# Two more weight slots, four slots opened at other points, and a smaller descriptor scratch in a decoder layer with 16 experts

**Profiler page.** How to read it: one execution, slowest core, us unless ns; L and a number is a source line. 1 busy time by engine, 2 the same in 40 slices (tenths; PEclk the granted TensorE clock), 3 DMA queues, 4 the chain that set the end, 5 groups by cost and what they waited for, 6 DMA issues and landing times.

```text
span 1073.6 us, 13742 instructions
## 1 busy us (share of the span) xinstructions
PE 997.0 (93%) x5384; PEld 611.9 (57%) x5384; DVE 516.2 (48%) x878; ACT 261.4 (24%) x340; POOL 105.3 (10%) x203
## 2 busy tenths in 40 slices
PE   3999999999999999999999999999999999888763
PEld 3986898599869877999875333332332323222211
DVE  4498889898978997756674001110101111000124
ACT  3433243224423341464311100110110001000002
POOL 3020211023002200300000000000000000000020
PEclk9999999999999999999999999999999999999978
DMA  9672685287529833966489999999999999999993
GB/s 220 192 249 88 214 267 199 79 277 270 172 90 293 282 133 119 292 233 209 160 338 387 410 410 409 409 410 410 409 410 410 409 409 410 409 409 410 410 324 84
DMA packets 117892, 314.72 MB, mean 293 GB/s; under 512 B 8170, under 2 KB 45466, under 8 KB 117808
## 3 DMA queue, kind: packets, MB, share of 16 engines
q1 hardware_dynamic: 101600, 263.95, 66.0%
q0 software_dynamic: 15952, 49.37, 13.8%
q10 hardware_dynamic: 272, 0.47, 0.2%
HBM read 288.98 MB, written 25.49 MB: 293 GB/s over the span
## 4 chain that ended last, share of the span: by engine, by line
PE 59%; SPq 15%; DVE 11%; DMA 9%; ACT 3%; issue 2%; DVEq 0%; ACTq 0%
PE bank L840 34%; PE bank L901 16%; SPq L597 14%; DMA wslot<-in_w_up_dram 4%; DVE lo L1285 3%; DMA wslot<-in_w_down_dram 3%; DVE cT L1595 2%; PE bank L881 2%; PE bank L1253 2%; DMA wslot<-in_w_gate_dram 2%; DMA x_in<-in_x_prompt_dram 1%; PE bank L1146 1%; DVE st L1739 1%; ACT hi L1280 1%; PE bank L908 1%
## 5 line engine op out<-in xcount | busy, mean ns | idle before, releaser
L901 PE MATMUL bank<-wslot,xg 128*64 128x512 f32 x1024 | 236.7, 599 | 16.1 <-DMA wslot<-in_w_gate_dram 7.7
L840 PE MATMUL bank<-xT_hi,hi 128*128 128x336 f32 x512 | 165.0, 322 | 3.1 <-DVE lo L1285 1.7
L840 PE MATMUL bank<-xT_hi,lo 128*128 128x336 f32 x512 | 163.0, 318 | 0.0
L840 PE MATMUL bank<-xT_lo,hi 128*128 128x336 f32 x512 | 162.8, 318 | 0.0
L1285 DVE TENSOR_TENSOR lo<-raw,hi 128x2048 fp32r<-128x2048 f32 x56 | 128.3, 2291 | 67.4 <-ACT hi L1280 34.6
L1926 DVE COPY xg<-bank 128x512 f32<-128x512 f32 (+1 forms) x17 | 11.0, 659 | 310.1 <-PE bank L881 310.1
L901 PEld LDWEIGHTS bank<-wslot,xg 128*64 128x64 f32 x1024 | 68.7, 136 | 157.2 <-issue 125.6
L1280 ACT ACTIVATE hi<-raw 128x2048 fp32r<-128x2048 f32 x47 | 90.0, 1914 | 194.4 <-PE bank L840 174.7
L901 PE MATMUL bank<-wslot,hT 128*64 128x512 f32 x512 | 119.2, 608 | 14.3 <-DMA wslot<-in_w_down_dram 14.1
L1595 DVE SCALAR_TENSOR_TENSOR cT<-W,vec,cT 128x336 f32<-128x336 f32 x240 | 118.7, 564 | 0.0
L840 PEld LDWEIGHTS bank<-xT_hi,hi 128*128 128x128 f32 x512 | 97.8, 191 | 4.0 <-DVE lo L1285 2.0
(11 more groups left out here) (287 smaller groups left out, 1157.6 us busy)
## 6 DMA issues: line engine op xcount, KB each, us to landing
wslot<-in_w_gate_dram SPq DMA_DIRECT2D x64, 1024.0 KB, 18.4
wslot<-in_w_up_dram SPq DMA_DIRECT2D x64, 1024.0 KB, 18.9
wslot<-in_w_down_dram SPq DMA_DIRECT2D x64, 1024.0 KB, 18.8
raw<-in_w_in_dram SPq DMA_DIRECT2D x40, 1024.0 KB, 6.1
st<-in_state_ret_dram POOLq DMA_DIRECT2D x32, 512.0 KB, 4.8
out_dram<-st POOLq DMA_DIRECT2D x32, 512.0 KB, 4.5
raw<-in_w_ret_o_dram SPq DMA_DIRECT2D x8, 1024.0 KB, 5.7
raw<-in_w_conv_o_dram SPq DMA_DIRECT2D x4, 1024.0 KB, 5.1
```

The lines of the kernel that those rows point to most:

```text
L840: i = pe.matmul(out, a, b, start=s, stop=e)
L901: last = pe.matmul(out[LOW * n:LOW * n + LOW, :], x[:, 2 * q + i, 0:LOW], w[:, i, n, :], start=q == 0 and i == 0, stop=q == 3 and i == 1)
```

**Old kernel.**

| what | value |
|---|---|
| time, median of 3 runs | 1077.39 us (1075.13 to 1079.43) |
| profiled execution: its own time | 1075.38 us |
| profiled execution: span | 1073.6 us |
| granted TensorE clock, mean | 0.989 |
| TensorE matmul (PE) busy | 997.0 us, 93% of the span |
| VectorE (DVE) busy | 516.2 us, 48% |
| ScalarE (ACT) busy | 261.4 us, 24% |
| GpSimd (POOL) busy | 105.3 us, 10% |
| DMA traffic | 314.72 MB, mean 293 GB/s |
| longest-lasting lines of the chain that ended last | PE L840 34%, PE L901 16%, sync queue L597 14% |

**Task.**

```python
h = x @ w_in + b_in                      # 1024 x 10240: q, k, v, g, conv a and b, merge gates r and c
...                                      # retention with 4 heads, causal convolution of width 31
mixed = (jax.nn.sigmoid(m_r) * ret_out + jax.nn.sigmoid(m_c) * conv_out) @ w_out
x = _layernorm(alpha * x + mixed, ln1_g, ln1_b)
x = _layernorm(alpha * x + _moe(x, w_router, b_router, w_gate, w_up, w_down), ln2_g, ln2_b)

def _moe(...):                           # 16 experts in 4 groups, the best 2 of the best group per token
    ...
    for e in range(N_EXPERTS):           # each w_gate[e], w_up[e], w_down[e] is 1024 x 1024
        he = jax.nn.silu(xt @ w_gate[e]) * (xt @ w_up[e])
        y = y + gates[:, e:e + 1] * (he @ w_down[e])
```

**Modification.** It gives the ring 23 slots instead of 21 and so issues 22 pieces early instead of 20. The scratch for the descriptors of dynamic transfers (those that GpSimd issues) is set to 2048 bytes, which leaves room in on-chip memory. Four slots now lie at `late_at`; the first two wait for the start of GATE, the other two for the end of the head loop's stores. All four are issued one after each round j of GATE; before, two were issued after rounds 1 and 2. Two further slots open at the end of CONV, between the loads for WOUT. The third expert also has a fixed place with 64 rows, and 13 are sorted. The rows beyond 64 of a wide expert get a buffer of their own.

```diff
-FIXED, WIDE_AT = 2, (6, 10)
+FIXED, WIDE_AT = 3, (6, 10)
...
-        slot_at = ([late_at, late_at + 8192, persistent, cT_at, cT_at + 8192] + [c_at + 8192 * i for i in range(5)]
-                   + [raw_at + 8192 * i for i in range(6)] + [m_at, cT_at + 16384, cT_at + 24576, ln_at, x1T_at])
+        slot_at = ([late_at + 8192 * i for i in range(4)] + [persistent, cT_at, c_at, c_at + 8192, cT_at + 8192]
+                   + [c_at + 8192 * i for i in range(2, 5)] + [raw_at + 8192 * i for i in range(6)]
+                   + [m_at, cT_at + 16384, cT_at + 24576, ln_at, x1T_at])
...
-        above = sb("above", [TT, SORTED, SORTED])
-        assert base[0] <= m_at + 4 * KT * T + 4 * T
-
-        base[0] = late_at + 2 * 8192
-        xg = sb("xg", [128, 2, KT, CAP])
+        xg_wide = sb("xg_wide", [128, KT, CAP - LOW])
+        assert base[0] <= ln_at
+
+        base[0] = late_at + 4 * 8192
+        xg = sb("xg", [128, 2, KT, LOW])
...
+        above = at("above", start["vec"], [TT, SORTED, SORTED])
...
             def early_unit(i):
                 if i < 2:
                     sp.wait_ge(group_done, GATE.start())
-                elif i == 2:
+                elif i < 4:
+                    sp.wait_ge(head_stored, H + 1)
+                elif i == 4:
                     sp.wait_ge(group_done, CONV.start())
-                elif i == 3:
+                elif i == 5:
                     sp.wait_ge(clo_ready, 1)
-                elif i < 10:
+                elif i < 8:
+                    sp.wait_ge(group_done, CONV.done("c3", 1))
+                elif i < 12:
                     sp.wait_ge(mlo_done, 2)
-                elif i < 12:
-                    sp.wait_ge(lo_ready, U_WOUT.idx(i - 8) + 1 + LEAD)
-                elif i < 17:
+                elif i < 14:
+                    sp.wait_ge(lo_ready, U_WOUT.idx(i - 10) + 1 + LEAD)
+                elif i < 19:
                     sp.wait_ge(group_done, WOUT.done("w12"))
                 else:
                     sp.wait_ge(x1_ready, 2 * NT)
...
             for j in range(4):
                 for u, name in enumerate(("mc", "mr")):
                     unit(U_GATE, u, j, [(0, 256, w_in_v[:, :, ds(j * 256 + OFF[name], 256)])])
-                if j in (1, 2):
-                    early_unit(j - 1)
+                early_unit(j)
...
                     if j == 1:
-                        early_unit(2 + u)
+                        early_unit(4 + u)
...
                     unit(U_WOUT, 2 * n + half, 0, [(0, 512, w_out_v[:, 4 * half:4 * half + 4, 512 * n:512 * n + 512])], T_view)
-            for i in range(4, EARLY):
+                if n == 0:
+                    early_unit(6)
+                    early_unit(7)
+            for i in range(8, EARLY):
                 early_unit(i)
...
-                        last = strips4(bank[2], [(x[:, 2 * q + i, LOW:CAP], w[:, i, n, :], q == 0 and i == 0, q == 3 and i == 1)
+                        last = strips4(bank[2], [(xg_wide[:, 2 * q + i, :], w[:, i, n, :], q == 0 and i == 0, q == 3 and i == 1)
...
-                        turned(xg[:, e % 2, :, LOW:CAP], b[:, 0:256]).then_inc(ev, 1)
+                        turned(xg_wide[:, :, :], b[:, 0:256]).then_inc(ev, 1)
...
-    nc = _bacc.Bacc("TRN2", target_bir_lowering=False, num_devices=1)
+    nc = _bacc.Bacc("TRN2", target_bir_lowering=False, num_devices=1, dynamic_dma_scratch_size=2048)
```

More of the change, by code:

```diff
@@ L640, in _ @@
                 now = {}
+                assert all(at_ < FIXED for _, at_, _ in ORDER[:EARLY])
                 for i in range(EARLY, len(ORDER)):
@@ L909, in strips4, with over @@
                     return last
-                def over(e, q, x):
+                def over(e, q):
                     if q == 0:
@@ L994, in gathered_path @@
                         if wide(e):
-                            over(e, q, x)
+                            over(e, q)
                         if q == 0 and e:
@@ L1458, in _ @@
             b, ev = full(PICK, "x0")
-            act.activation(xg[:, 0, :, 0:LOW].rearrange("p (n k) c -> p n k c", n=2), b[:, :].rearrange("p (k n c) -> p n k c", k=4, n=2), ACT.Copy).then_inc(ev, 1)
+            act.activation(xg[:, 0, :, :].rearrange("p (n k) c -> p n k c", n=2), b[:, :].rearrange("p (k n c) -> p n k c", k=4, n=2), ACT.Copy).then_inc(ev, 1)
             act.wait_ge(most_ready, 1)
@@ L1929, in tokens @@
                     b, ev = full(GAT, f"x{e}")
-                    turned(xg[:, e % 2, :, 0:LOW], b[:, :]).then_inc(ev, 1)
+                    turned(xg[:, e % 2, :, :], b[:, :]).then_inc(ev, 1)
                     if wide(e):
                         b, ev = full(GAT, f"v{e}")
-                        turned(xg[:, e % 2, :, LOW:CAP], b[:, 0:256]).then_inc(ev, 1)
+                        turned(xg_wide[:, :, :], b[:, 0:256]).then_inc(ev, 1)
                 def pick(e):
```

**Outcome.** The edit hardly moved the run time (+0.46%).

The changed kernel takes 1081.49 us, the median of 8 runs (1079.05 to 1087.38), beside 1076.89 us for the kernel before in 8 runs. The ratio is 1.0046, with a 95% interval from 1.003 to 1.0063. So it is slower by about 5.0 us, where 4.6 us less was forecast. The profiled execution took 1079.05 us, its span is 1077.2 us.

A forecast was written before the change was run, and what follows sets the result against it. The prediction took the supply of expert weights by DMA at 410 GB/s to bound the kernel's end. Its sum was 1077.4 - 5.1 + 0.5 = 1072.8 us, between 1069 and 1078.5.

The forecast's parts named there:

- that term: Around 430 us: a projection load leaves after 430 us, behind the first early piece, into a full DMA; about 0.5 us of stall.
- slack of about 5 us: The projection load's split began at 439.67 us and TensorE needs it about 5 us later.
- the earlier slots fill stretches in which the DMA is partly idle: Before 560 us: the four slots opened earlier use partly idle DMA time and only empty the time before 560 us further.
- The smaller scratch for dynamic transfers should cost nothing: Dynamic transfers: no cost, as their queue is sparse after 450 us until the final gathers.
- The step on the gain: Expert weight stream from about 560 us: two more pieces already in, at 2.56 us each, gain 5.1 us.
- The strongest way to slower: Loads pushed back around 430 to 460 us and gathers held up by smaller scratch: 12 us of TensorE stall, 1084 us.
- the middle band of the chances: Whole kernel: a time within 0.5% of the kernel before, given a chance of 0.47.

**Why the prediction was wrong.**

The kernel became slower because the early expert pieces go out one round of the merge gates sooner, and there they stand in the DMA ahead of the projection loads that TensorE waits for. With the pieces put back to their old points and all else as changed, the ratio to the kernel before fell from 1.0046 to 0.9979, so the order costs 1.0046 / 0.9979 = 1.0067, about 7.2 us (4.5 to 9.9 us, an estimate from the two intervals). The trace shows it in one place: the stretch of the gates from the split of the second gate unit to the last layer-norm sum takes 32.6 us in the kernel before, 42.1 us in the changed one and 32.6 us with the pieces put back.

The step that failed is the size of that term. The prediction saw that the first piece would now wait for the last head matmul, that the projection load behind it would leave after 430 us instead of at 423.88 us, and that the DMA would be full; all this happened. From a slack of about 5 us it then said "I expect about 0.5 us of stall". The stall was 9.5 us. Two things in that step were wrong:

- The 5 us between the start of the load's low-part split and its use by TensorE were no slack. VectorE works in them, on the split and on the convolution taps and sums behind it, and TensorE already waited 0.8 us for it there; in the changed kernel it waited 7.7 us. What could be lost at no cost was the time that the landed load lay in its buffer before its split, 8.3 us.
- The prediction counted how late the load would leave, and not how long it would then lie in the DMA. It left 6.2 us later and landed 14.5 us after it left, where it had been 5.3 us. Together that is 15.3 us, 7.1 us more than it could lose. The next round's load, which can leave only once this one has been split, took another 16.1 us instead of 10.8, and brought the stretch to its 9.5 us.

A wait of the sync engine at that place with no piece loaded there makes 2.5 us of the stretch; its 2.4 us by time are not clear of noise. Moving the first piece ahead alone, with that wait, gives 7.1 us of the stretch, and moving the second alone 6.9 us, though no load is then held by a wait. So the main part is the piece in front, not the wait. The costs do not add up singly, since both moved give 9.5 us: the next round's load then leaves later anyway, and the second piece, sent 14.5 us before it and not 5.9 us, delays it less (16.1 us to land, not 20.5). In the run with the second piece moved alone the DMA was full from 450 to 460 us at 209 GB/s, of which the sync engine's loads got 116, so one more piece in front there takes about 9 us (an estimate) and not the 2.56 us of the expert stage.

The prediction also held that the earlier slots fill stretches in which the DMA is partly idle. It had the row that said otherwise, a share of 1.00 from 430 to 440 us, and used it only for a small surcharge.

A second step failed: "The smaller scratch for dynamic transfers should cost nothing" was argued from the time after 450 us. The smaller scratch alone in the kernel before makes it slower by a ratio of 1.0025 (1.0008 to 1.0042), 2.7 us. The loss is at the start, where GpSimd pauses for 6.7 to 8.9 us before three of its small loads, and TensorE waits 3.7 us for the last of them.

The step on the gain was right. Two slots were put at 2 x 2.56 = 5.1 us, and between the first expert's result and the last gather the changed kernel won back 4.8 us of its delay; with the order changed in the ring of 21 slots it won nothing. (The third fixed place came with the slots in every run; its part in the 4.8 us is not shown.) Three figures that were measured apart from each other, +6.5 us for the order alone in the kernel before (ratio 1.006), +2.7 us for the scratch alone and -4.8 us for the slots by the trace, make +4.4 us, where 5.0 us were measured.

The strongest way to slower, as the prediction named it, was 12 us of stall from loads pushed back around 430 to 460 us and gathers held up by the scratch. The first half is what happened. The gathers were not held up; the scratch cost at the start instead. That 9.5 and 2.7 us come near the 12 us is thus in part luck. The ratio of 1.0046 lies just inside the middle band of the chances, within 0.5%, but on the side that the forecast did not take.

**What to carry to other kernels.**

A prefetch moved earlier pays only if it goes into time in which the DMA is idle and nothing with a deadline is issued behind it. Before moving one, look at the loads that follow it on the same queue: compare their time from issue to landing with the slack up to their first use, at the rate that the DMA reaches in that stretch and not at its best. Slack is only the time that a landed load lies untouched; work that still has to be done on it before TensorE can start is none. And where a change takes room from a reserve, look at the stage that uses the reserve most; here it was the first 30 us, far from the stage that gained the room.

**What was not expected of the hardware.**

- A full DMA share is no rate: in the run with the second piece moved alone the share was 1.07 at 209 GB/s from 450 to 460 us, with GpSimd's transfers in flight. It was 1.02 at 361 GB/s with the sync engine's loads almost alone (kernel before, 462 to 467 us), and 1.02 at 410 GB/s in the expert stage.
- With 2048 bytes of scratch GpSimd stood still for 8.89, 6.71 and 6.74 us between small loads at the start, which follow one another at once with the default. The sparse later transfers took little harm: the last head's state stores were issued 0.2 us further apart, and the six final gathers 1.2 to 1.3 us apart with either size.
- Issuing one expert piece kept the sync engine's queue for 6.61 us at 434.44 us in the changed kernel. The issues of pieces from 480 to 620 us took 0.37 to 0.88 us each, those from 620 to 1000 us, with the DMA full throughout, 0.37 to 5.83 us.
